# Sums of gathered expert rows: from two engines to TensorE alone, in a two-layer trunk with a PEER mixer

**Profiler page.** How to read it: one execution, slowest core, us unless ns; L and a number is a source line. 1 busy time by engine, 2 the same in 40 slices (tenths; PEclk the granted TensorE clock), 3 DMA queues, 4 the chain that set the end, 5 groups by cost and what they waited for, 6 DMA issues and landing times.

```text
span 3378.9 us, 30188 instructions
## 1 busy us (share of the span) xinstructions
PE 2620.1 (78%) x8860; PEld 1543.6 (46%) x8860; DVE 2454.6 (73%) x5632; ACT 808.9 (24%) x1860; POOL 2314.8 (69%) x2059
## 2 busy tenths in 40 slices
PE   8886767898886766887887786889878687666666
PEld 7675323665464422664454442566546342222222
DVE  2326986777868996768877997768776898666664
ACT  2521212144321212133321121233331121111111
POOL 0002777767876777767775777767777677777776
PEclk9878899998898898999798899999899799888889
DMA  5115999999999999999999999999999999999999
GB/s 184 61 45 195 355 370 372 411 398 361 333 394 356 371 347 370 411 412 371 370 391 369 384 381 356 391 411 357 348 344 411 345 357 360 377 406 409 409 409 357
DMA packets 311314, 1187.52 MB, mean 351 GB/s; under 512 B 34544, under 2 KB 34544, under 8 KB 298352
## 3 DMA queue, kind: packets, MB, share of 16 engines
q0 software_dynamic: 294912, 1073.87, 83.3%
q1 hardware_dynamic: 16240, 111.72, 8.3%
HBM read 1183.36 MB, written 2.10 MB: 351 GB/s over the span
## 4 chain that ended last, share of the span: by engine, by line
POOL 36%; DMA 20%; PE 20%; issue 11%; DVE 6%; ACT 1%; DVEq 0%; ACTq 0%; POOLq 0%
DMA v_rows<-expert_v,idx 19%; POOL v_rows L1486 18%; POOL u_rows L1473 18%; PE acc L750 11%; PE bank L469 3%; PE bank L460 3%; DVE u_rows L1412 2%; DMA u_rows<-expert_u,idx 1%; DVE X L1430 1%; PE bank L632 1%; DVE arena L1036 1%; DVE arena L1286 0%; DVE arena L1294 0%; PE bank L451 0%; DVE arena L1298 0%
## 5 line engine op out<-in xcount | busy, mean ns | idle before, releaser
L750 PE MATMUL acc<-v_rows,diag 128*128 128x512 f32 x2728 | 1491.9, 683 | 671.3 <-DMA v_rows<-expert_v,idx 605.6
L1412 DVE CUSTOM_DVE_ANT_0 u_rows<-u_rows,h 128x1024 f32<-128x1024 f32 x1024 | 1242.2, 1222 | 547.8 <-DMA u_rows<-expert_u,idx 543.7
L1473 POOL DMA_INDIRECT u_rows<-expert_u,idx x1024 | 1138.8, 1112 | 624.5 <-issue 304.8
L1486 POOL DMA_INDIRECT v_rows<-expert_v,idx x1024 | 1172.7, 1145 | 382.0 <-issue 265.3
L750 PEld LDWEIGHTS acc<-v_rows,diag 128*128 128x128 f32 x2728 | 536.5, 213 | 1416.9 <-issue 1177.1
L1430 DVE SCALAR_TENSOR_TENSOR X<-v_rows,wgt,X 128x1024 f32<-128x1024 f32 x342 | 439.6, 1285 | 73.4 <-DMA v_rows<-expert_v,idx 66.6
L1028 ACT ACTIVATE diag<-consts,wgt 128x128 f32<-128x128 f32 x682 | 255.5, 395 | 835.6 <-PE acc L750 634.2
L460 PE MATMUL bank<-HT,w_ring 128*128 128x256 f32 x1792 | 414.4, 387 | 3.8 <-DVE HT L1036 3.8
L460 PEld LDWEIGHTS bank<-HT,w_ring 128*128 128x128 f32 x1792 | 350.6, 196 | 97.5 <-issue 52.9
L469 PE MATMUL bank<-w_ring,HT 128*128 128x256 f32 (+1 forms) x1280 | 276.5, 373 | 0.0
L469 PEld LDWEIGHTS bank<-w_ring,HT 128*128 128x128 f32 x1280 | 238.6, 193 | 53.1 <-issue 24.6
(11 more groups left out here) (186 smaller groups left out, 1949.7 us busy)
## 6 DMA issues: line engine op xcount, KB each, us to landing
w_ring<-weights SPq DMA_DIRECT2D x100, 1024.0 KB, 8.0
u_rows<-expert_u,idx POOLq DMA_INDIRECT x1024, 6.7
v_rows<-expert_v,idx POOLq DMA_INDIRECT x1024, 6.7
X<-in_x SPq DMA_DIRECT2D x2, 1024.0 KB, 6.5
out<-X SPq DMA_DIRECT2D x4, 512.0 KB, 6.5
n2w_wide<-parameters SPq DMA_DIRECT2D x2, 512.0 KB, 8.7
params<-parameters SPq DMA_DIRECT2D x2, 412.0 KB, 7.7
consts<-constants SPq DMA_DIRECT2D x1, 749.5 KB, 6.4
```

Of the source, the lines that this page charges most:

```text
L750: last = T.matmul(acc[:, at_h], diag[:, i % DIAG_RING], v_rows[:, t % V_RING, at_h], start=(at_t == 0), stop=(t == max(q for q in range(t ...
L1412: made(V.tensor_tensor_reduce(out=rows_u, in0=rows_u, in1=h2[:], scale=1.0, scalar=0.0, op0=ALU.mult, op1=ALU.add, accum_out=dots[:, b % 2 ...
L1473: pool.indirect_dma_start(out=u_rows[:, s % U_RING, :], out_offset=None, in_=u_dram, in_offset=bass.IndirectOffsetOnAxis(ap=idx[:, n % 2, ...
L1486: pool.indirect_dma_start(out=v_rows[:, t % V_RING, :], out_offset=None, in_=v_dram, in_offset=bass.IndirectOffsetOnAxis(ap=idx[:, t // PE ...
```

**Starting point.**

| | before |
|---|---|
| median time | 3388.63 us |
| profiled execution, its own time | 3380.71 us |
| span of its trace | 3378.9 us |
| TensorE (PE) busy | 2620.1 us, 78% |
| VectorE (DVE) busy | 2454.6 us, 73% |
| ScalarE (ACT) busy | 808.9 us, 24% |
| GpSimd (POOL) busy | 2314.8 us, 69% |
| mean granted TensorE clock | 0.897 |
| gathers, share of the 16 DMA engines' span | 83.3% |
| VectorE's sums of v (L1430) | 342 rows, 1285 ns each |
| ScalarE's diagonals (L1028) | 682, 395 ns each |

**Reference program.**

```python
def block(xb):                                  # 128 tokens
    ...                                         # product keys choose 8 heads x 16 experts for each token
    g = jax.nn.softmax(cv, axis=-1)
    u = u_tab[eidx]                             # (128, 8, 16, 1024) gathered rows
    v = v_tab[eidx]
    a = jax.nn.gelu(jnp.einsum('thkd,td->thk', u, xb).astype(jnp.float32), approximate=False)
    return jnp.einsum('thk,thkd->td', (g * a).astype(v.dtype), v)
```

**Patch.** TensorE sums every row of v. `of_vector` and its tables go; VectorE keeps only the addition of `acc` to X at the end of each block of 128 rows. ScalarE makes a diagonal for each of the 1024 rows, where it made 682. The row counters on the semaphores become the row's own number. The order of the phases and the sizes of the rings are as before.

```diff
-def of_vector(t):
-    step, slot = divmod(t, PER_STEP)
-    if slot + LAG < TRUNK_AT:
-        return t % 16 == 15
-    return t % 4 == 3 if step == STEPS - 1 else t % 2 == 1
-
-BY_VECTOR = [of_vector(t) for t in range(GATHERS)]
...
-                if t >= 0 and not BY_VECTOR[t]:
-                    i = before(t)[0]
+                if t >= 0:
                     if at_t == 0 and t:
                         pe.wait_ge(sig("x_done"), t // SLOTS)
-                    pe.wait_ge(sig("diag"), i + 1)
+                    pe.wait_ge(sig("diag"), t + 1)
                     pe.wait_ge(sig(f"v_in{t % V_RING}"), 16 * (t // V_RING + 1))
                     for half in range(2):
                         at_h = slice(half * 512, (half + 1) * 512)
-                        last = T.matmul(acc[:, at_h], diag[:, i % DIAG_RING], v_rows[:, t % V_RING, at_h],
+                        last = T.matmul(acc[:, at_h], diag[:, t % DIAG_RING], v_rows[:, t % V_RING, at_h],
...
-                if 0 <= t < GATHERS and not BY_VECTOR[t]:
-                    i = before(t)[0]
+                if 0 <= t < GATHERS:
                     act.wait_ge(sig("weights"), t // TOPK + 1)
-                    if i >= DIAG_RING:
-                        act.wait_ge(sig("v_used"), i - DIAG_RING + 1)
+                    if t >= DIAG_RING:
+                        act.wait_ge(sig("v_used"), t - DIAG_RING + 1)
...
-                if t >= 0 and BY_VECTOR[t]:
-                    dve.wait_ge(sig(f"v_in{t % V_RING}"), 16 * (t // V_RING + 1))
-                    dve.wait_ge(sig("weights"), t // TOPK + 1)
-                    if before(t)[1]:
-                        dve.wait_ge(sig("v_used_vector"), before(t)[1])
-                    made(V.scalar_tensor_tensor(Xb, v_rows[:, t % V_RING, :], wgt[:, b % 2, at_t:at_t + 1], Xb, ALU.mult, ALU.add),
-                         "v_used_vector")
                 if t >= 0 and at_t == SLOTS - 1:
-                    dve.wait_ge(sig("v_used"), before(t + 1)[0])
-                    dve.wait_ge(sig("v_used_vector"), before(t + 1)[1])
+                    dve.wait_ge(sig("v_used"), t + 1)
                     made(V.tensor_tensor(Xb, acc[:], Xb, ALU.add), "x_done")
...
-                        old = t - V_RING
-                        if BY_VECTOR[old]:
-                            pool.wait_ge(sig("v_used_vector"), before(old)[1] + 1)
-                        else:
-                            pool.wait_ge(sig("v_used"), before(old)[0] + 1)
+                        pool.wait_ge(sig("v_used"), t - V_RING + 1)
```

More of the change, by code:

```diff
@@ L44 @@
 ROUTED_AT, TRUNK_AT, FIRST_AT = 86, 90, PER_STEP - 2
-def of_vector(t):
-    step, slot = divmod(t, PER_STEP)
-    if slot + LAG < TRUNK_AT:
-        return t % 16 == 15
-    return t % 4 == 3 if step == STEPS - 1 else t % 2 == 1
-BY_VECTOR = [of_vector(t) for t in range(GATHERS)]
-VECTOR_SUMS = [0, *(int(n) for n in np.cumsum(BY_VECTOR))]
 CONST, PARAM = {}, {}
@@ L420, in col_of @@
             return kb // 2 * 512 + kb % 2 * PAIR
-        def before(v):
-            return v - VECTOR_SUMS[v], VECTOR_SUMS[v]
         def phases_after(slot):
@@ L749, in tensor_program @@
                         at_h = slice(half * 512, (half + 1) * 512)
-                        last = T.matmul(acc[:, at_h], diag[:, i % DIAG_RING], v_rows[:, t % V_RING, at_h],
-                                        start=(at_t == 0), stop=(t == max(q for q in range(t - at_t, t - at_t + SLOTS) if not BY_VECTOR[q])))
+                        last = T.matmul(acc[:, at_h], diag[:, t % DIAG_RING], v_rows[:, t % V_RING, at_h],
+                                        start=(at_t == 0), stop=(at_t == SLOTS - 1))
                     made(last, "v_used")
@@ L1021, in scalar_program @@
                 t = s - LAG + DIAG_LEAD
-                if 0 <= t < GATHERS and not BY_VECTOR[t]:
-                    i = before(t)[0]
+                if 0 <= t < GATHERS:
                     act.wait_ge(sig("weights"), t // TOPK + 1)
-                    if i >= DIAG_RING:
-                        act.wait_ge(sig("v_used"), i - DIAG_RING + 1)
+                    if t >= DIAG_RING:
+                        act.wait_ge(sig("v_used"), t - DIAG_RING + 1)
                     b, at_t = divmod(t, SLOTS)
-                    made(S.activation(diag[:, i % DIAG_RING], ident, ACT.Copy, scale=wgt[:, b % 2, at_t:at_t + 1]), "diag")
+                    made(S.activation(diag[:, t % DIAG_RING], ident, ACT.Copy, scale=wgt[:, b % 2, at_t:at_t + 1]), "diag")
                 run.upto(phases_after(s))
```

**Estimate beforehand.** Gathers bound most of the span, but TensorE would overfill the dense stages: +148 us there with gaps, less perhaps 20 us of VectorE relief, net about +125, giving 3515 us (3420 to 3620).

**Effect.** Run time went up by 2.3%.

The changed kernel takes 3462.77 us (median of 9 runs, 3450.24 to 3480.29), beside 3385.47 us for the kernel before in the same comparison (10 runs, 3374.01 to 3405.31). The ratio is 1.0228, 95% interval 1.0199 to 1.0257: about 77 us slower. The profiled execution of the changed kernel took 3467.47 us, its span is 3465.6 us, 86.7 us more than the span before.

What follows compares the result with a forecast made beforehand.

Steps and rivals of the forecast that it cites:

- what bounds the stages, and on which side of the balance they end: Three dense stages: gathers bound before; with all rows TensorE's work exceeds the windows by 36, 13 and 24 us.
- the allowance for gaps: Dense stages: TensorE, in order and waiting for banks, diagonals and rows, fills 95% of the time; 1433 us becomes 1508, +148.
- the windows: Stretches of 400, 480 and 480 us in the three dense stages, where TensorE needs 1433 us for 1360, about 73 more.
- the relief of VectorE: Routing stages: some ten rows at each step's start and four more leave VectorE, 1.29 us each, perhaps 20 us saved.
- the last step does not matter: Last step: TensorE needs 1.8 to 2.3 us a row of the 2.56 us a slot's gathers take; no change.

**Why the prediction was right.**

**The main cause.** The change takes the kernel from 3385 to 3463 us because TensorE has no room for all rows of v in the three dense stages, where it also computes the next step's projections and attention. There it is busy 550 of 557.5, 511 of 530 and 557 of 565 us after the change, and these stages grow by 35, 15 and 37.5 us in the traces; the rest of the kernel keeps its length. One stage differed by up to 12.5 us between two kernels with the same work in it, while the sum of the three agreed, so the 87.5 us in all are firmer than the 15. That it is TensorE's time, and not the rows' place in its order, was shown by a kernel that left all rows on TensorE with the same diagonals, buffers and waits, and multiplied only half of each row's columns (the other sums are left out): 3332 us. And since TensorE stood idle for only 34 us of the three stages, a better order or more row buffers could have given back no more than about that; neither was tried.

**Right: what bounds the stages, and on which side of the balance they end.** The prediction took TensorE's other work from the trace before, scaled it by the granted clock to full clock, and added all rows at 1.83 us. By the same rule (busy time less that of the rows, times the granted clock) the full dense stages have (447.9 - 188.6) x 0.93 = 241, 204 and 238 us of other work; after the change 244, 201 and 246 us were measured (TensorE's busy time less that of the rows). A row took 1.85 to 1.88 us there. So 166 rows at 1.83 us (304 us) and the other work make 545, 508 and 541 us, for stages that lasted 522.5, 515 and 527.5 us: TensorE had become the longer side in the first and the third, and was all but full in the second.

**Wrong in size: the allowance for gaps, and the windows.** The forecast was 3515 us, 52 us too long, with 148 us for the dense stages where 87.5 were measured. It assumed that TensorE, in order and waiting for banks, diagonals and rows, could fill only 95% of the three windows, which added 75 us to the 73 us that it lacked at full clock. It filled 98.7%, 96.4% and 98.6%: 34 us of 1652 were idle, 2%. In the third stage it waited 4.2 us for rows of v and about 4 us for anything else. TensorE, now the limit, mostly found its inputs ready, and the others waited for it: GpSimd's wait for TensorE to free a row buffer rose from 28.3 to 104.5 us in that stage. With 2% in place of 5%, the prediction's 1433 us of work for 1360 become 1462, +102; with that term alone mended, and the relief below taken at nothing, it would have said about 3490.

The rest lies in the windows. The 73 us were the excess of three windows inside the stages, 1360 of 1565 us. Over the whole stages the same rule gives 1594 us for 1565, only +29: the parts outside the windows have 161 us of work for 205. Against this, TensorE's work came out 24 us longer than the rule says (other work 691 for 683 us, rows 927 for 911). So 29 + 24 + 34 us of idle time make up the 87.5 us, where the forecast had 73 + 75. Two terms were some 40 us too large each, and a third was too small; that the time still fell well inside the range owes something to the range's width.

**Wrong, and small: the relief of VectorE.** Some 20 us were expected back from the routing stages, where VectorE is nearly full: about a third of the 59 us that the 46 rows summed there take on VectorE at 1.29 us, a share for which the prediction gives no reason. In the traces these changed by 0, -2.5 and -5 us. A kernel that moved only 63 rows to TensorE, 16 in the routing stages and 47 in the last step, took 3389.56 us beside 3388.19 (ratio 0.9981 to 1.0026): no gain. It left the ten rows at each step's start with VectorE, so for them the stage times alone speak.

**Right: the last step does not matter.** There the gathers run at 404 to 409 GB/s before and after, 427.5 and 425 us, with TensorE busy 322 of 425 us.

**The loss is a threshold, not a price for each row.** With 201 of the 342 rows moved (every fourth dense row still on VectorE) the kernel took 3365.86 us, 0.7% less than before; with 270 moved (every eighth) 3390.49 us, the same as before; with all 342 it took 3462.77. From the second to the third of these kernels TensorE's busy time in the three stages grew by 99 us, from 1519 to 1618; 17 us of that went into time in which it had stood idle, and the stages became 82.5 us longer, which is what did not fit.

What remains open is why the kernel with half the columns has dense stages of 507.5 us where those of the kernel before last 515 to 527.5 us with the DMA engines nearly as busy (0.98 to 1.01, and 1.00 to 1.01); no run separates VectorE's and TensorE's part in that. Nor do the runs say where the 0.7% comes from that the kernel with every fourth dense row on VectorE gained.

**What to carry to other kernels.**

Before work is moved to an engine, add up that engine's work stage by stage: its present busy time times its granted clock, plus the new work at the price of a row in a busy run, against the length of the stage. Where the sum stayed under the stage's length, with every fourth or every eighth dense row left on VectorE, the move was free or better here. Where it is over, expect more than the bare excess: here 29 us by the sum and 87.5 us measured, since the work took 24 us longer than the sum and TensorE, though it was the limit, was 96 to 99% full and not 100%. Take the whole stage, not its densest part. These figures are of one kernel. Of the splits of the dense rows that were timed (half, a quarter, an eighth or none on VectorE) a quarter was best: TensorE was 90 to 96% busy and the DMA engines at 0.99 to 1.00, with VectorE at two thirds.

**What the runs showed of the hardware.**

In these runs TensorE's busy time grew less than the work given to it, since the granted clock was higher with more work. From slot 90 of the last step on TensorE sums rows and does nothing else. The lines are of that stretch, the kernel before, then the changed one, the rows alone:

```profile
2905.00:3332.50 427.50, 286.38 (x497) 106.47 (x497) 0.86 1.02 404
```

```profile
2990.00:3415.00 425.00, 322.05 (x661) 111.62 (x660) 1.00 1.03 409
```

A third more rows (497 to 661 records) cost only 35.7 us more: a row took 286.38 / (497/4) = 2.30 us at a mean granted clock of 0.86 and 1.95 us at 1.00, and 2.30 x 0.86 is 1.98. The kernel with half the columns had 328 records there, half as many, and was still busy for 288.07 us, at a mean clock of 0.65. The mean is one over stretches at 2.4 and at 1.2 GHz; before, TensorE stood idle a third of the time there. The busy share alone does not tell the clock: it was 67% before and 69% with half the columns, at clocks of 0.86 and 0.65. The Trainium skill says in "TensorE: Matmul & The Clock Gate", section "What's actually happening", that the clock follows how busy the engine has been; these two lines agree with it: 67% and 76% busy, 0.86 and 1.00.

Matmul busy time was a sound measure of a full TensorE here. "Perfetto Trace Analysis" of the Trainium skill, section "Identifying the Most-Contended Engine", calls it a poor measure of how close one is to the roofline, and judges TensorE's headroom by the arithmetic rate reached and by the busy share of the weight loads. For the narrower question whether TensorE has room left in a stage, the measurement decides otherwise: in the first dense stage of the changed kernel the weight loads were busy 342.23 of 557.5 us, 61%, while the matmuls were at 98.7% at a granted clock of 0.99, and there was no room. With 21 rows of that stage (39 us) left on VectorE it was 35 us shorter.
